# The last column halves of a mixture-of-experts layer: addition, final norm and output in another order

**Trace summary.** How to read it: one execution, slowest core, us unless ns; L and a number is a source line. 1 busy time by engine, 2 the same in 40 slices (tenths; PEclk the granted TensorE clock), 3 DMA queues, 4 the chain that set the end, 5 groups by cost and what they waited for, 6 DMA issues and landing times.

```text
span 693.8 us, 6566 instructions
## 1 busy us (share of the span) xinstructions
PE 517.7 (75%) x2683; PEld 246.9 (36%) x2683; DVE 198.5 (29%) x332; ACT 62.3 (9%) x130; POOL 12.9 (2%) x56
## 2 busy tenths in 40 slices
PE   2999999999997995774585668548755956775664
PEld 0454788548455441520161134106102501520121
DVE  1055546993855322112021111201021120102012
ACT  3040001110141000000010000000000100001002
POOL 3020000000001000000000000000000000000000
PEclk9979999996999999898899669788988976898697
DMA  9999895896396999999999999999999999999992
GB/s 305 389 312 386 314 314 202 286 341 229 145 363 242 358 409 409 365 409 410 363 413 409 410 392 411 410 407 386 410 410 379 411 409 410 397 410 409 358 400 102
DMA packets 77904, 247.93 MB, mean 357 GB/s; under 512 B 5667, under 2 KB 5691, under 8 KB 77886
## 3 DMA queue, kind: packets, MB, share of 16 engines
q1 hardware_dynamic: 77886, 247.68, 92.2%
HBM read 246.63 MB, written 1.05 MB: 357 GB/s over the span
## 4 chain that ended last, share of the span: by engine, by line
DMA 47%; PE 36%; SPq 13%; DVE 2%; issue 1%; ACT 1%; DVEq 0%; ACTq 0%
DMA late_gate<-in_expert_w_down 24%; DMA ring<-in_expert_w_gate 18%; PE ps L551 8%; PE ps L564 6%; SPq L433 5%; SPq L436 5%; PE ps L750 4%; PE ps L651 4%; PE ps L771 3%; PE ps L541 2%; DMA ring<-in_ada_w 2%; DMA arena<-in_expert_w_down 2%; PE ps L526 2%; PE ps L737 1%; SPq L445 1%
## 5 line engine op out<-in xcount | busy, mean ns | idle before, releaser
L750 PE MATMUL ps<-ring,arena 128*32 128x512 f32 x768 | 120.6, 760 | 78.4 <-DMA ring<-in_expert_w_up 62.8
L771 PE MATMUL ps<-late_gate,arena 128*32 128x512 f32 x480 | 66.1, 686 | 39.8 <-DMA late_gate<-in_expert_w_down 32.4
L750 PEld LDWEIGHTS ps<-ring,arena 128*32 128x32 f32 x768 | 24.7, 126 | 167.8 <-DMA ring<-in_expert_w_up 98.1
L737 PE MATMUL ps<-arena,xn 128*128 128x128 f32 x256 | 63.1, 423 | 8.9 <-DVE arena L1372 8.5
L737 PEld LDWEIGHTS ps<-arena,xn 128*128 128x128 f32 x256 | 61.6, 335 | 18.1 <-issue 17.6
L551 PE MATMUL ps<-ring,late_gate 128*128 128x512 f32 x128 | 58.4, 613 | 1.7 <-ACT late_gate L916 1.7
L750 PE MATMUL ps<-arena 128*32 128x512 f32 x256 | 36.5, 695 | 13.7 <-DMA arena<-in_expert_w_gate 13.7
L771 PEld LDWEIGHTS ps<-late_gate,arena 128*32 128x32 f32 x480 | 14.5, 118 | 86.8 <-DMA late_gate<-in_expert_w_down 51.7
L564 PE MATMUL ps<-late_gate,ring 128*128 128x256 f32 x192 | 41.9, 379 | 0.0
L564 PEld LDWEIGHTS ps<-late_gate,ring 128*128 128x128 f32 x192 | 36.3, 190 | 5.3 <-issue 0.5
L1361 DVE TENSOR_SCALAR arena<-arena 128x512 f32<-128x512 f32 x8 | 3.4, 427 | 121.0 <-ACT arena L997 121.0
(11 more groups left out here) (222 smaller groups left out, 334.1 us busy)
## 6 DMA issues: line engine op xcount, KB each, us to landing
ring<-in_expert_w_up SPq DMA_DIRECT2D x32, 2048.0 KB, 23.8
late_gate<-in_expert_w_down SPq DMA_DIRECT2D x30, 2048.0 KB, 12.5
ring<-in_expert_w_gate SPq DMA_DIRECT2D x16, 2048.0 KB, 14.0
arena<-in_expert_w_gate SPq DMA_DIRECT2D x16, 2048.0 KB, 17.6
ring<-in_ada_w SPq DMA_DIRECT2D x12, 2048.0 KB, 11.9
ring<-in_w_in SPq DMA_DIRECT2D x7, 2048.0 KB, 12.0
ring<-in_w_out SPq DMA_DIRECT2D x2, 2048.0 KB, 9.8
ring<-in_expert_w_down SPq DMA_DIRECT2D x4, 512.0 KB, 11.1
```

The lines of the kernel that those rows point to most:

```text
L737: last = mm(ps_xy[:, j * P:(j + 1) * P], xn[:, t, j::KD], pick[:, t, :], start=(t == 0), stop=(t == TT - 1))
L750: last = mm(dst[SLOTS * k:SLOTS * (k + 1), :], xgT[:, j, SLOTS * k:SLOTS * (k + 1)], w[:, k, jj, :], start=(j == 0), stop=(j == KD - 1))
L771: last = mm(ps_xy[SLOTS * k:SLOTS * (k + 1), n * 512:(n + 1) * 512], hidT[:, j, SLOTS * k:SLOTS * (k + 1)], w(k), start=(j == 0), stop=(j ...
```

**Timings so far.**

| what | value |
|---|---|
| median of 3 runs | 699.82 us (693.58 to 700.71) |
| the profiled execution: its time, its span | 695.51 us, 693.8 us |
| TensorE matmuls busy, share of the span | 517.7 us, 75% |
| VectorE busy, ScalarE busy | 198.5 us (29%), 62.3 us (9%) |
| input read from HBM, mean rate | 246.63 MB, 357 GB/s |
| mean granted TensorE clock | 0.870 of full speed |
| chain that ended last | DMA 47%, PE 36%, SyncE's queue 13%, DVE 2%, ACT 1% |

**Task.**

```python
def rms_norm(x, g):
    xf = x.astype(jnp.float32)
    y = xf * lax.rsqrt(jnp.mean(xf * xf, axis=-1, keepdims=True) + EPS)
    return (y * g.astype(jnp.float32)).astype(x.dtype)

# hier_moe, for each group gi of 8 experts
    hid = jax.nn.silu(a) * u * combine[:, gi, :, None]
    out = out + jnp.einsum('nef,efd->nd', hid, w_down[gi])

# the layer's end, and the function's
    x = x + gate_f * hier_moe(h, ...)
return rms_norm(x, norm_final_g)
```

**Change tried.** The scatters of column half 0 now follow `expert_out` of half 0, ahead of the wait for the second half's weights. ScalarE writes the squares of the final norm to scratch instead of `xn`, and VectorE multiplies half 0 of `acc` by `final_g` into `xn` before it scales the second half of `y_sb`. After a tile's reciprocal, VectorE does the fused multiply on half 1 alone. Half 0 of `xn` still has to be multiplied by the reciprocal: VectorE does it for tile 0, ScalarE for tile 1. Each store waits for both halves of its tile.

```diff
--- before.py
+++ after.py
@@ -200,6 +200,8 @@
         ea = front([F])
         hidT = front([KF, P])
         y_sb = front([D])
+        xgT_flat = xgT.rearrange("p j s -> p (j s)")
+        square_out = [xgT_flat[:, 0:U], xgT_flat[:, U:2 * U], hid, ea]
 
         ps = ctx.enter_context(nc.psum_tensor("ps", [P, 8, 512], F32))
 
@@ -329,6 +331,7 @@
         acc_open = sem("acc_open")
         acc_done = sem("acc_done")
         out_ready = sem("out_ready")
+        gained = sem("gained")
 
         block = ctx.enter_context(nc.Block())
 
@@ -447,7 +450,7 @@
                                  [:, 2:4, n * 512:(n + 1) * 512]).then_inc(last_full[n], 16)
             out_rows = out.rearrange("b (t p) d -> t (b p) d", p=P)
             for t in range(TT):
-                sp.wait_ge(out_ready, t + 1)
+                sp.wait_ge(out_ready, 2 * t + 2)
                 sp.dma_start(out_rows[t], xn[:, t, :]).then_inc(out_written, 16)
             sp.wait_ge(out_written, 16 * TT)
 
@@ -852,8 +855,7 @@
                 for j in (2, 3):
                     last = expert_out(j, n, lambda k: last_w[n][:, k, j - 2, :])
                 last.then_inc(down_used, 1)
-            pe.wait_ge(placeT_ready, q + 2)
-            for n in range(2):
+                pe.wait_ge(placeT_ready, q + 2)
                 pe.wait_ge(y_ready, q + (n + 1))
                 for t in range(TT):
                     scatter(t, n, True).then_inc(acc_done, 1)
@@ -882,7 +884,8 @@
             def square(which, t, part, cols):
 
                 src = acc[:, t, cols] if which == 2 else x_sb[:, t, cols]
-                nc.scalar.activation(xn[:, t, cols], src, ACT.Square, scale=D ** -0.5,
+                dst = xn[:, t, cols] if which < 2 else square_out[2 * part + t]
+                nc.scalar.activation(dst, src, ACT.Square, scale=D ** -0.5,
                                      accum_out=mean_sq[:, which, t, part:part + 1]).then_inc(squares, 1)
                 n_sq[0] += 1
 
@@ -1013,6 +1016,10 @@
                 for t in range(TT):
                     act.wait_ge(acc_done, n * TT + t + 1)
                     half_norm(2, t, n)
+            act.wait_ge(gained, TT)
+            act.wait_ge(last_step, TT)
+            nc.scalar.activation(xn[:, TT - 1, 0:U], xn[:, TT - 1, 0:U], ACT.Copy,
+                                 scale=inv_rms[:, 2, TT - 1:TT]).then_inc(out_ready, 1)
 
 
         @block.vector
@@ -1391,16 +1398,22 @@
             hidden_turned(q)
             for n in range(2):
                 cols = slice(n * U, (n + 1) * U)
+                if n == 1:
+                    for t in range(TT):
+                        dve.wait_ge(squares, 4 * TT + 2 * t + 1)
+                        tt(xn[:, t, 0:U], acc[:, t, 0:U], final_g[:, 0:U], ALU.mult).then_inc(gained, 1)
                 dve.wait_ge(down_used, q * KF + (3 + n))
                 tt(y_sb[:, cols], ps_xy[:, cols], gate_ffn[:, cols], ALU.mult).then_inc(y_ready, 1)
-
-
             for t in range(TT):
                 dve.wait_ge(root_ready, 2 * TT + t + 1)
                 v.reciprocal(inv_rms[:, 2, t:t + 1], rms[:, 2, t:t + 1]).then_inc(last_step, 1)
                 dve.wait_ge(last_step, t + 1)
-                stt(xn[:, t, :], acc[:, t, :], inv_rms[:, 2, t:t + 1], final_g[:, :],
+                stt(xn[:, t, U:D], acc[:, t, U:D], inv_rms[:, 2, t:t + 1], final_g[:, U:D],
                     ALU.mult, ALU.mult).then_inc(out_ready, 1)
+                if t < TT - 1:
+                    dve.wait_ge(gained, t + 1)
+                    ts(xn[:, t, 0:U], xn[:, t, 0:U], inv_rms[:, 2, t:t + 1], None,
+                       ALU.mult).then_inc(out_ready, 1)
 
 
 _INS = ["x", "c", "positions", "ada_w", "ada_b", "norm_mix_g", "norm_ffn_g", "w_in", "conv_w", "conv_b", "beta_ret",
```

**Estimate beforehand.** The kernel waits for its last down weights until 680.37 us, leaving 13.4 us to win from. Terms 2.6 + 0.65 - 0.4 = 2.85 us (0.4%) less gave 697.0 us, range 691.0 to 700.3.

**Effect.** New time over old: 0.9951, so close to no change.

The changed kernel took 692.86 us in the median of 22 runs, the kernel before 696.14 us in 22. The ratio is 0.9951, 95% interval 0.9929 to 0.9973, so 3.4 us less (1.9 to 4.9). Single runs of either kernel lie up to 11 us apart, so that where the time goes has to be read from the traces.

What follows compares the result with a forecast made beforehand.

Steps and rivals of the forecast that it cites:

- The clock: TensorE's last expert products: scatters of half 0 fill the idle gap, so they run at full clock; 1.6 us won.
- Scatters and squares off the path: After the last products: half 0's scatters (1.85 us) and two squares leave the path, VectorE's gate multiply (0.69) joins; 1.0 us.
- The landing of the last weights: Wait before the last products: weights arrive until 680.37 us, untouched by the change; 0.6 us idle left after the early scatters.
- VectorE's early multiplies fit into its idle time: VectorE before the last steps: its first-half multiplies fit into 6.06 us of idle time.
- The split of the last multiplies: End of kernel: two fused multiplies of 1.28 us become 0.69 + 0.43 + 0.69 and two short steps; 0.65 us less.
- The stores take back 0.4 us: Final stores: they come closer together than their transfers are long, estimated to cost 0.4 us.
- The way to end slower: Half 0's scatters at half clock (3.7 us) delay the last products 1.3 us, also at 0.50; 700.5 us; over 1% slower 0.03.

**Why the prediction was right.**

The forecast was a gain of 2.85 us, 0.4%, and 697.0 us with a range of 691.0 to 700.3. Measured: 3.4 us less (ratio 0.9951, interval 0.9929 to 0.9973), 692.86 us; in the traces the tail, from the start of the products of half 0 to the end of the span, fell from 20.10 to 16.88 us, by 3.22.

The main cause is the order on TensorE: with the scatters of half 0 put ahead of the wait for the last weights and nothing else changed, the tail fell to 17.09 us, 3.01 of the 3.22 (0.60 of it by an earlier start of the last products, of which below). The largest single part of it is TensorE's clock, 1.59 us. The last products are the 16 matmuls on the last weights to land, those of column half 1; the products of half 0 are the 16 before them. Step by step:

- **The clock, forecast 1.6 us: right.** I had argued that the early scatters break the idle gap, so that the last products run at the full clock. They took 1.92 us at a granted clock of 1.00, where they had taken 3.52 at 0.50. This is shown by filling the gap with matmuls of the same size whose result nobody reads and keeping the old order: 1.92 us again, and 1.59 us less up to the square of tile 0, half 1, which releases the last steps. That kernel, with more work and none taken away, had a ratio of 0.9957 to the kernel before (0.9927 to 0.9988). It is not the start that counts: with the gap filled the last products started 6.27 us after those of half 0, and with the split of the last multiplies alone, TensorE's order as before, 6.25 us after them; there they had 2.69 us of idle time before them and took 3.20 us. The Trainium skill, "TensorE: Matmul & The Clock Gate", section "HAM oscillation — how this bites in real kernels", describes the same pattern: groups of matmuls that wait for transfers, after which each group starts at half rate. The trace of the kernel before agrees, with 0.50 from the start behind 3.23 us of idle time. It was not so each time: in a second execution of it, and with the split alone, the last products started at 1.00 behind 3.49 and 2.69 us and fell to 0.50 from about 0.5 to 0.7 us on; the stretch up to that square was as long, 6.49 us against 6.43.
- **Scatters and squares off the path, forecast 1.0 us: right within 0.2.** At the same clock, the old order took 4.84 us from the start of the last products to that square, the new one 3.96: 0.88 us.
- **The landing of the last weights, forecast to be untouched by the change, with 0.6 us of idle time left ahead of it: wrong.** There was no idle time. The early scatters ended 6.16 us after the products of half 0 had started, near the 6.1 of the forecast, but the last weights had landed 5.33 us after that start, where it was 6.62 in the kernel before. The start of the last products moved from 6.67 to 6.16, which gives 0.51 us of the 3.22, and the scatters held them back by the other 0.8. With useless matmuls in the wait for the weights of half 0 too, the scatters ended before the landing and the tail was 16.09 us, 0.79 less. The change seems to have a part in the landing: the five profiles with matmuls in the wait for the last weights have 5.30 to 5.34 us, the three with an empty wait (the kernel before twice, the split alone) 6.21 to 6.63. In these three a 16 KB packet of instructions starts 3.8 to 3.9 us after the start of the products of half 0 and runs for 1.1 us among the last weights, whose late packets follow it one by one; in the changed kernel it starts at 5.2, behind them. That this packet delays them is inferred from the times and stays open, as no run moves it alone.
- **What the landing leaves open in the clock's part.** No run has an empty wait and an early landing. With a landing at 5.3 the old order would have waited 1.9 us, and other groups of 16 products behind 1.83 and 1.86 us of idle time ran in 1.92 us. So an early landing might have saved the clock's 1.6 us too, without the early scatters.
- **VectorE's early multiplies fit into its idle time: right.** They took 0.69 us each and ended before the last products did; VectorE then still waited 0.43 us for the products.
- **The split of the last multiplies, forecast 0.65 us less: right, 0.60, in part by luck.** I had 0.69 and 0.43 us for the halves from rows of other instructions; they took 0.75 and 0.48, and 1.28 for a whole. A row of the same operation and size stood in the page before, with a mean of 752 ns:

```profile
L1065 DVE SCALAR_TENSOR_TENSOR part<-ring,cvec,part 128x512 f32<-128x512 f32 x48 | 36.1, 752 | 1.7
```

  The three pieces together were 0.17 us too small in the forecast. The small steps between them, for which it had left 0.10, cost nothing net: from the start of the first multiply to the end of the last it was 2.67 us before and 2.04 after. Two halves cost more than a whole. The Trainium skill, "VectorE: DVE Perf Modes", section on the TRN2 errata, says that an instruction with a source in SBUF pays a fixed cost beside its length. This multiply reads `final_g` from SBUF and `acc` from PSUM, and 2 x 0.75 against 1.28 agrees.
- **The stores take back 0.4 us: right, 0.36.** From the last multiply to the end of the span it was 3.11 us before and 3.47 after, as the two tiles are now ready 0.89 us apart (684.94 and 685.83 us) and not 1.39 (689.30 and 690.69), while the transfer of each, 0.52 MB at about 400 GB/s, still needs 1.3 us. So the split is worth 0.24 us net, and with it alone, in the old order, the kernel had a ratio of 1.0006 (0.9973 to 1.0038): nothing that runs can show.
- **The way to end slower, with the early scatters at the half clock and 700.5 us: did not come about.** They took 1.96 us at 1.00, although the products of half 0 had begun at 0.50: the clock was 0.93 over the last 0.5 us of those. The 700.5 held more than its 1.3 us of delay: added to 699.82 and less the 1.25 us won without the clock, that gives 699.9, and the other 0.6 us of waiting had no number behind it.

The sum of the steps is 1.59 + 0.88 + 0.60 - 0.36 + 0.51 = 3.22 us. **The time itself, 697.0, missed by 4.1 us**, far more than the steps did. It was counted from the median of three runs of the kernel before, 699.82 us; its median over 22 runs is 696.14, and that less the forecast 2.85 is 693.3. So two steps failed: the landing of the last weights, put as untouched, and the base of the time. The width of the range, taken from the spread of the runs, is what covered the base.

**What to carry to other kernels.**

Look for the last group of matmuls that waits for a transfer and read its granted clock: if it starts at the half clock, work that is due anyway belongs in the wait, and it pays twice, once as work taken off the path and once through the clock (0.88 and 1.59 us here). Work put ahead of a wait can hold up what follows when the transfer comes early, by 0.8 us here; compare its end with the landing in several profiles. Read the landing itself and not the start of the matmuls behind it, as they differ once there is no idle time, and do not take it as fixed: here it came 1.3 us earlier when the wait was filled. Where a gain is a few microseconds and the runs lie up to 11 apart, count the forecast as a difference, and read the end of the trace in pieces from a common event.

**What the runs showed of the hardware.**

- Two useless matmuls (four instructions, 1.95 us) in a wait of 3 us shortened the 16 matmuls behind it from 3.52 to 1.92 us.
- Idle time ahead of the last products and the clock they ran at: 0 to 0.59 us, full; 2.69 us, 1.00 over the first 0.3 us, 0.64 over the first 1.8 and then 0.50; 3.49 us, 0.75 over the first 1.3 us and then 0.50; 3.23 us, 0.50 from the start. The clock can fall while the engine works again, after the wait is over, and then the cost moves on to the matmuls behind (scatters 4.25 us instead of 3.70).
- With a 16 KB packet of instructions, 1.1 us long, among the last packets of the weights, the last transfer took 12.3 to 12.8 us from issue to landing in three executions; with that packet behind the last weights, 11.4 to 11.5 us in four. In the changed kernel with useless matmuls ahead of the products of half 0 too, it began before the last weights had come, and the transfer took 11.6 us all the same.
